# Rounded three-product units in the last block, a tenth extra expert tile, idle products in waits, later loads of masks and memory

### What is the reference?

```python
# first_block, each of two layers: mixer, then experts
x = x + g_m * y                      # attention (layer 0) or short convolution (layer 1)
x = x + g_f * ec_moe(modulate(x, norm_ffn[l], sh_f, sc_f), router_w[l],
                     moe_w_gate[l], moe_w_up[l], moe_w_down[l])
# ec_moe: every expert takes its 32 best tokens
aff = softmax(h @ w_router); g, idx = top_k(aff.swapaxes(1, 2), 32)
a = silu(xs @ w_gate[e]) * (xs @ w_up[e]);  y = (a @ w_down[e]) * g     # each matrix 1024 x 1024
# second_block
h = rmsnorm_2(x, norm_mix_g)
hm = mlstm_chunkwise(...); y_m = sigmoid(o_pre) * rmsnorm_2(hm, m_out_g)        # 512 wide
o_a = causal_block_attention(q, k, v); y_a = rmsnorm_2(o_a, a_out_g)            # 512 wide
x = x + concatenate([y_m, y_a]) @ w_out                                         # 1024 x 1024
mem_n = rmsnorm_2(mem, norm_mem_g)
q = rmsnorm_2((rmsnorm_2(x, norm_x_g) @ wq_x), xq_norm_g)                       # 1024 x 512
k, v = split(mem_n @ wkv_x); o = attention(q, rmsnorm_2(k), v)                  # 4 heads of 128
x = x + o @ wo_x                                                                # 512 x 1024
x = x + square(relu(rmsnorm_2(x, norm_ffn_g) @ w_ff1)) @ w_ff2
```

### What was edited?

Five things are changed. (1) out2, qx and ox are split into rounded value (ACT) and remainder (DVE), as are the rows that they multiply, and PE takes three float32r products for each plain one. `LATE` numbers these units: eight halves of out2, two of qx, four halves of ox. The splits are placed between the steps of the attentions, the out2 halves for hm move from the sixth and eighth step of attention "b" and behind it to the seventh and behind it, and the norm of the cross keys (kx) moves into attention "b". (2) Each layer has a tenth extra tile of expert 1, in two halves in two places. To make room, `take_w` is dropped, the weighted picks being formed per expert. (3) PE runs products that nobody reads in the routing waits (2, 5 and 1 of 512 columns) and five of 256 columns ahead of the conv block's rows. (4) The loads of memory and of the mask tables go behind the first two input units of the last block instead of ahead of them. (5) The gate of the expert outputs has its own tile.

```diff
+       [(("qx", _u), 0, 8) for _u in range(2)] + [(("ox", _u), 0, 4) for _u in range(4)]
+
+LATE_BEHIND = [(), (), (), (), (0,), (1,), (2,), (3,), (), (4, 6), (5, 7), (5, 7), (9,), (9,)]
 
 
...
             pass
         ring = sb("ring", [P, SLOTS, UNIT])
+        with nc.sbuf_tensor("table_split", [P, TABLE_COLS + 3072], F32R) as table_split:
+            pass
         table = sb("table", [P, TABLE_COLS + 3072])
...
@@ -435,7 +445,33 @@
         spare = [ring[:, (base[2] + i) % SLOTS, :] for i in range(SLOTS - TAIL)]
         mem_raw, mem_n, memT = carve(spare[0], 0, TT, D), carve(spare[1], 0, TT, D), carve(spare[2], 0, KD, SEQ)
         kx, vx = carve(spare[3], 0, TT, 512), carve(spare[3], 4, TT, 512)
-        part2 = mem_raw
+        part2 = carve(S, 39, TT, D)
+        at_free = TABLE_COLS / 256.0
+        TBR, HTR = table_split[:, :], hT_split[:, :, :]
+        spare_hi = [ring_split[:, (base[2] + i) % SLOTS, :] for i in range(3)]
+        hm_hi, hm_lo = HTR[:, 0:4, :], carve(TBR, at_free + 8, 4, SEQ)
+        oa_hi, oa_lo = HTR[:, 4:8, :], carve(TBR, at_free, 4, SEQ)
+        h3_hi, h3_lo = HTR, carve(TBR, at_free + 4, KD, SEQ)
+        ox_hi, ox_lo = carve(scratch_split[:, :], 44, 4, SEQ), carve(TBR, at_free, 4, SEQ)
+        late_read = {}
+
+        def late_hi(n):
+
+            if n >= 12:
+                return HTR[:, 4 * (n % 2):4 * (n % 2) + 4, :]
+            kk = LATE[n][2]
+            tile_, half = {8: (2, 0), 9: (0, 0), 10: (1, 0), 11: (1, 1)}.get(n, (n % 2, n % 4 // 2))
+            v = spare_hi[tile_][:, half * 1024:half * 1024 + kk * 256]
+            return v.rearrange("p (k n) -> p k n", k=kk)
+
+        def late_signal(n, kind):
+
+            return sig(("query_" if LATE[n][0][0] == "qx" else "late_") + kind)
+
+        def late_unit(n, tensor):
+
+            key, k0, kk = LATE[n]
+            return tensor[:, seating(seat[key])[0], k0 * 256:(k0 + kk) * 256].rearrange("p (k n) -> p k n", k=kk)
...
+        def whole(tile_):
+            return tile_[:, 0:D], tile_[:, D:2 * D]
...
+            if isinstance(e, int) and e == 1 and s < EXTRA - 1:
+                return whole(extra[l][s]), extra_landed[s], 16 * (l + 1)
+            if isinstance(e, int) and e == 1 and s == EXTRA - 1:
+                return two_halves, extra_landed[s], 32 * (l + 1)
...
+        def pe_late(pe, n, name, h, rows=None, ts=range(TT), bank=None):
+
+
+            key, k0, kk = LATE[n]
+            if 0 in ts:
+                late_signal(n, "split").take(pe)
+                T = tile(pe, name, bank=bank)
+            else:
+                T = banks[place[name][0]]
+            hi, lo = late_hi(n), late_unit(n, ring_split)
+            whole_bank = len(ts) == TT
+            for i, (ht, wt) in enumerate(((h[0], hi), (h[0], lo), (h[1], hi))):
+                for k2 in range(0, kk, 2):
+                    if rows and i != 1:
+                        sig(rows[i // 2]).take(pe)
+                    for t in ts:
+                        for k in (k2, k2 + 1):
+                            mm = nc.tensor.matmul(T[:, t * 256:t * 256 + 256], ht[:, k, t * P:(t + 1) * P], wt[:, k, :],
+                                                  start=(i + k == 0 and t == ts[0]), stop=(i == 2 and k == kk - 1),
+                                                  skip_group_check=True)
+            if TT - 1 in ts:
+                done(name, mm)
+                late_read[n] = (full[place[name][0]], place[name][1])
+                release[seat[key]] = late_read[n]
...
+            pe.wait_ge(free[3], turns[3])
+
+            def keep_clock(n):
+
+                for _ in range(n):
+                    nc.tensor.matmul(banks[3][:, :], ident, x[:, 0, 0:512], start=True, stop=True)
+
+            keep_clock(2)
...
+            keep_clock(5)
...
+            keep_clock(1)
...
-            sig("diag_ready").take(pe)
             for b in range(4):
                 T = tile(pe, f"n1.{b}")
+                if b == 0:
+                    for _ in range(5):
+                        nc.tensor.matmul(T[:, 0:256], ident, x[:, 0, 0:256], start=True, stop=True)
+                    sig("diag_ready").take(pe)
...
-                elif i in (6, 8):
-                    u = i // 2 - 3
+                elif i == 7:
                     for b in range(2):
                         copied(pe, f"hmT.{b}")
-                    pe_natural(pe, ("out2", u), f"out2m.{u}", hT, KD, 256, last=False, ks=range(4))
+                    pe_late(pe, 0, "out2m.0", (hm_hi, hm_lo))
 
             def score2(T, i):
                 h, t = i // 2, i % 2
@@ -1173,13 +1251,12 @@
...
             pe_attend(pe, "b", 8, lambda i: i % 2 + 1, score2,
                       lambda i, b: kv[:, b, (i // 2) * 256 + P:(i // 2) * 256 + 256], beside_attention)
-            for u in range(2, 4):
-                pe_natural(pe, ("out2", u), f"out2m.{u}", hT, KD, 256, last=False, ks=range(4))
+            for u in range(1, 4):
+                pe_late(pe, u, f"out2m.{u}", (hm_hi, hm_lo))
             sig("oa_ready").take(pe)
             pe_turn_rows(pe, "oaT", oa, 4)
             for u in range(4):
-                pe_natural(pe, ("out2", u), f"out2.{u}", hT, KD, 256, ks=range(4, KD),
-                           need="oaT" if u == 0 else None)
+                pe_late(pe, 4 + u, f"out2.{u}", (oa_hi, oa_lo), ("oa_hi", "oa_lo") if u == 0 else None)
                 if u == 1:
                     sig("kx_ready").take(pe)
...
-                pe_natural(pe, ("qx", u), f"qx.{u}", hT, KD, 256, need="n3" if u == 0 else None)
+                pe_late(pe, 8 + u, f"qx.{u}", (h3_hi, h3_lo), ("h3_hi", "h3_lo") if u == 0 else None)
...
-            for b in range(2):
-                copied(pe, f"oxT.{b}")
             for u in range(4):
-                pe_natural(pe, ("ox", u), f"ox.{u}", oxT, 4, 256)
+                pe_late(pe, 10 + u, f"ox.{u}", (ox_hi, ox_lo), ("ox_hi", "ox_lo") if u == 0 else None)
...
                         step(V.tensor_tensor(aff, aff, bc(ss[:, 0:2].unsqueeze(2), [P, 2, NEXP]), ALU.mult))
-                        for t in range(TT):
-                            ins = V.tensor_tensor(take_w[:, t, :, :], take_p[:, t, :, :],
-                                                  bc(aff[:, t, :].unsqueeze(2), [P, NEXP, CAP]), ALU.mult)
-                        step(ins)
                     if not first:
                         v.wait_ge(rep_turned, e + e0)
                     for j in range(4):
-                        ins = V.tensor_copy(w_rep[:, :, j, :], take_w[:, :, e, :])
+                        ins = V.tensor_tensor(w_rep[:, :, j, :], take_p[:, :, e, :],
+                                              bc(aff[:, :, e].unsqueeze(2), [P, TT, CAP]), ALU.mult)
...
+            def rest_of_turned(name, given, lo, hi, mod, tiles, last=None):
+
+                for b in tiles:
+                    T = product(v, f"{name}.{b}")
+                    sig(given).take(v)
+                    for k in (2 * b, 2 * b + 1):
+                        ins = V.scalar_tensor_tensor(out=lo[:, k, :], in0=T[:, k % 2 * SEQ:(k % 2 + 1) * SEQ],
+                                                     scalar=mod(k)[0], in1=hi[:, k, :], op0=ALU.mult, op1=ALU.subtract)
+                        if k % 2 == 0:
+                            step(ins)
+                    empty(v, f"{name}.{b}", ins)
+                    if last:
+                        give(last, V.tensor_copy(st[:, 248:249], ident[:, 0:1]))
+
+            def rest_late(n):
+                key = LATE[n][0]
+                q, filled, _ = seating(seat[key])
+                v.wait_ge(landed[q], 16 * filled)
+                late_signal(n, "hi").take(v)
+                done_ = late_signal(n, "split")
+                done_.give(V.tensor_tensor(late_unit(n, ring_split), late_unit(n, ring), late_hi(n), ALU.subtract))
+                v.wait_ge(done_.sem, done_.given)
...
@@ -1942,19 +2045,46 @@
                         sums(i - 1)
                     if i >= 3:
                         outs(i - 3)
-
+                    beside[name](i)
+
+            def beside_b(i):
+                if i == 1:
+                    rest_of_turned("hmT", "hm_hi", hm_lo, hm_hi, plain("m_out_g_2"), range(2))
+                elif i == 2:
+                    for n in range(2):
+                        copied(v, f"kvx.{n}")
+                    norm4_sums(kx, sq2, 0)
+                elif i == 3:
+                    norm4_sums(kx, sq2, 1)
+                    norm4_means()
+                elif i == 4:
+                    rest_late(0)
+                elif i == 5:
+                    give("kx_ready", norm4_scaled(kx))
+                    rest_late(1)
+                elif i == 6:
+                    rest_late(2)
+                elif i == 7:
+                    rest_late(8)
+                elif i == 8:
+                    rest_late(3)
+
+            beside = {"b": beside_b, "c": lambda i: None}
             attend("b")
```

(169 more changed lines are left out.)

11 lines of the change are left out of this document (4 added, 7 removed).

### Where does the old version spend its time?

The page is one execution under the profiler, slowest core; times in us unless marked ns, Lnnn a source line. Parts: engine busy times, 40 slices in busy tenths (PEclk is TensorE's granted clock), DMA queues, the critical chain, the costliest instruction groups (busy, mean ns, idle before and its releaser), DMA issues.

```text
span 1676.9 us, 29699 instructions
## 1 busy us (share of the span) xinstructions
PE 1334.8 (80%) x12432; PEld 902.8 (54%) x12432; DVE 547.2 (33%) x1175; ACT 348.4 (21%) x616; POOL 27.9 (2%) x54
## 2 busy tenths in 40 slices
PE   4899996776676675789877667667667999899999
PEld 3798583432233232389734323223234888779997
DVE  2575664111000010147531101001013674455554
ACT  2412531000000000053400000000003332344443
POOL 2020100000000000000000000000000000000000
PEclk8999997988878778799989887787778999999999
DMA  9988798999999999994799999999999541355540
GB/s 341 356 278 305 257 404 359 418 422 422 422 422 422 422 422 422 413 360 163 268 381 417 422 422 422 422 422 422 421 421 390 197 133 33 126 176 181 195 152 26
DMA packets 145646, 548.36 MB, mean 327 GB/s; under 512 B 9711, under 2 KB 77713, under 8 KB 96297
## 3 DMA queue, kind: packets, MB, share of 16 engines
q1 hardware_dynamic: 142928, 542.97, 82.5%
q10 hardware_dynamic: 1080, 3.64, 0.6%
q0 software_dynamic: 1568, 0.77, 0.4%
HBM read 546.29 MB, written 1.05 MB: 326 GB/s over the span
## 4 chain that ended last, share of the span: by engine, by line
PE 44%; DMA 43%; DVE 7%; ACT 2%; issue 2%; SPq 1%; DVEq 0%; ACTq 0%
DMA ring<-in_moe_w_up 33%; PE bank L700 8%; DMA ring<-in_moe_w_down 7%; PE bank L526 6%; PE bank L804 6%; PE bank L566 5%; PE bank L1227 5%; PE bank L827 2%; PE bank L595 2%; DMA ring<-in_ada_w 1%; DMA ring<-in_w_in 1%; DMA ring<-in_attn_w_in 1%; DVE ring_split L1548 1%; PE bank L715 1%; PE bank L1156 1%
## 5 line engine op out<-in xcount | busy, mean ns | idle before, releaser
L804 PE MATMUL bank<-ring,scratch 128*32 128x256 f32 x3840 | 302.5, 467 | 144.3 <-DMA ring<-in_moe_w_up 100.8
L804 PEld LDWEIGHTS bank<-ring,scratch 128*32 128x32 f32 x3840 | 134.4, 129 | 296.8 <-DMA ring<-in_moe_w_up 153.9
L827 PE MATMUL bank<-ring,scratch 128*32 128x256 f32 x2016 | 159.9, 469 | 49.6 <-DMA ring<-in_moe_w_down 35.5
L1504 DVE COPY scratch<-bank 128x256 f32<-128x256 f32 x32 | 13.6, 424 | 432.9 <-PE bank L813 432.9
L700 PE MATMUL bank<-scratch_split,ring_split 128*128 128x256 f32 x1248 | 151.4, 283 | 3.7 <-DVE ring_split L1548 3.7
L700 PEld LDWEIGHTS bank<-scratch_split,ring_split 128*128 128x128 f32 x1248 | 150.5, 191 | 5.3 <-DVE ring_split L1548 4.1
L827 PEld LDWEIGHTS bank<-ring,scratch 128*32 128x32 f32 x2016 | 68.2, 132 | 135.0 <-DMA ring<-in_moe_w_down 63.3
L1548 DVE TENSOR_TENSOR ring_split<-ring,ring_split 128x2048 fp32r<-128x2048 f32 x48 | 110.1, 2293 | 75.8 <-ACT ring_split L2125 75.7
L2112 ACT ACTIVATE scratch<-bank 128x256 f32<-128x256 f32 x32 | 12.3, 383 | 485.0 <-PE bank L804 485.0
L526 PE MATMUL bank<-ring,hT 128*128 128x256 f32 (+1 forms) x512 | 111.7, 377 | 1.3 <-DVE hT L1315 0.7
L2125 ACT CAST ring_split<-ring 128x2048 fp32r<-128x2048 f32 x48 | 91.4, 1906 | 57.2 <-PE bank L1227 36.7
(11 more groups left out here) (443 smaller groups left out, 1441.1 us busy)
## 6 DMA issues: line engine op xcount, KB each, us to landing
ring<-in_moe_w_down SPq DMA_DIRECT2D x126, 1024.0 KB, 26.5
ring<-in_moe_w_gate SPq DMA_DIRECT2D x120, 1024.0 KB, 24.9
ring<-in_moe_w_up SPq DMA_DIRECT2D x120, 1024.0 KB, 26.7
ring<-in_ada_w SPq DMA_DIRECT2D x48, 1024.0 KB, 9.0
ring<-in_w_ff SPq DMA_DIRECT2D x32, 1024.0 KB, 5.3
ring<-in_conv_w_in SPq DMA_DIRECT2D x12, 1024.0 KB, 12.5
ring<-in_attn_w_in SPq DMA_DIRECT2D x10, 1024.0 KB, 11.2
ring<-in_w_in SPq DMA_DIRECT2D x7, 1024.0 KB, 11.8
```

The costliest lines, as they stand in the source:

```text
L804: mm = nc.tensor.matmul(GU[32 * j:32 * j + 32, m * 256:(m + 1) * 256], xs[:, k % 2, 16 * k - k % 2 * 16:16 * k - k % 2 * 16 + 32], W[:, (k ...
L827: mm = nc.tensor.matmul(Y[32 * g:32 * g + 32, 0:256], actT[:, b, 32 * j:32 * j + 32], W[:, b * D + g * 256:b * D + (g + 1) * 256], start=( ...
```

### How fast was the old version?

| what | value |
| --- | --- |
| time, median of 3 runs | 1679.03 us (1678.18 to 1682.02) |
| the profiled execution's own time | 1678.73 us, span 1676.9 us |
| PE, weight load, DVE, ACT busy | 80%, 54%, 33%, 21% of the span |
| HBM read | 546.29 MB, mean 326 GB/s over the span |
| granted PE clock, mean | 0.886 |
| chain that ended last | PE 44%, DMA 43%, DVE 7% |

### What happened to the run time?

New time over old: 0.9959, so close to no change.

The changed kernel takes 1672.16 us (median of 11 runs, 1665.59 to 1677.06) against 1678.78 us for the kernel before (11 runs): a ratio of 0.9959, 95% interval 0.9948 to 0.9971. That is 6.6 us saved where 14 were forecast, or half of it. The profiled executions span 1670.0 and 1676.9 us, so their difference, 6.9 us, is close to that of the medians and can be divided by stage.

The account below looks back on a forecast made before the run. DMA was taken to bound the two expert stages, PE the part behind them. Experts 6, rounding 6, later loads 1.4 and conv block idle products 0.6 sum to 14 us saved, 1665 us; range 1657 to 1674 us.

Parts of the forecast that it names:

- the experts' gain: Both expert stages: a tenth tile and idle products, which keep PE's clock up, together save most of 6.9 us, 6 us.
- two terms of 6 us: Expert stages: 6 us from tenth tile and idle products; last block: 6 us from rounding out2, qx and ox.
- a third: Ahead of the conv block: idle products give perhaps 0.6 us.
- the tenth tile: First expert of each layer: DMA gets 1.05 MB, 2.5 us, to move per pause; with idle products, 6 us saved.
- 6 of the 10.1 us from rounding: out2, qx and ox: eight units at 1.26 us save 10.1 us of PE time, of which 6 us remain.
- about 4 us of the 10 back as waits: Before out2, qx and inside the attentions: ACT and DVE work returns about 4 us as waits.
- the later memory loads: First input unit: its weights no longer queue behind memory and masks, saving 1.4 us of a 1.7 us wait.
- The strongest way to the other side: DVE order, late memory and idle products delaying routing cost 10 us in last block, 4 elsewhere: 1682 us; slower: 0.04.
- the rival's price: Last block: 10 us of waits, in the strongest way to the other side.

### Why was the prediction half right?

**The direction was right, the size was twice too large.** The forecast was 1665 us, 14 us saved; measured were 1672.2 us and 6.6 us. The main cause of the measured gain is the idle products: put into the kernel before alone they took it to a ratio of 0.9972 (0.9959 to 0.9986), and the changed kernel without them was left at 0.9987 (0.9973 to 1.0002), against 0.9959 with everything. That is about 4.7 of the 6.6 us. The forecast had given them 0.6 us of their own, ahead of the conv block, and a share of the experts' gain; ahead of the conv block alone they brought 2.7 us (from layer 0's last expert output to the first product behind the turned rows it took 12.94 us before and 10.24 us after). What the other changes brought together, 0.13% in the kernel without idle products, is not clear of zero. That 1672.2 us lies inside the stated 1657 to 1674 us is therefore partly luck: two terms of 6 us failed, and a third was larger than forecast.

**How the idle products pay.** Before, PE was busy for 0.07 of the 4 us ahead of the conv block's rows and for 1.45 of 5 us late in the routing, and its granted clock fell to 0.50, which is the lower of its two levels (1.2 of 2.4 GHz). The 32 products that turn the conv block's rows then took 6.53 us, with idle products 3.84 us; the first 128 products of expert 0 in layer 1 took 9.59 us, with idle products 7.11 us. The stretch from layer 0's last expert output to layer 1's first went from 153.0 to 146.7 us, back to 152.0 us with the idle products taken out. In all six executions with idle products it took 146.2 to 150.2 us. The Trainium skill, "TensorE: Matmul & The Clock Gate", section "What's actually happening", says that the clock follows how busy PE has been and that the same kernel finds its slow matmuls ending at other points from run to run; the traces agree: with the same idle products those 128 products took 7.11, 8.55 or 8.80 us.

**Wrong: the tenth tile.** The step was that a tenth tile gives DMA 2.5 us to move in each pause, so that with the clock most of 6.9 us, 6 us, would be gained in the experts. The pause at layer 0's first expert did vanish (333 and 270 GB/s became 412 and 397); in layer 1 it did so in the profiled execution (267 and 238 became 408 and 424), but stayed in three others with ten tiles and idle products (233 to 275 GB/s). But an extra tile is used once. When expert 1 has been read, only the 12 ring tiles hold weights, and DMA cannot be more than 12 tiles ahead; whatever lead it had beyond that it loses there. It showed as a new dip to 284 and 322 GB/s from expert 1 to expert 2, and layer 0's experts ended no sooner (711.9 against 711.3 us). With nine extra tiles and all else of the change the kernel took 1672.38 us, ratio 0.9968 (0.9955 to 0.9982), whose interval holds the 0.9959 with ten; the dip was gone there too, 423 and 412 GB/s. From first to last output layer 0 took 417.1 to 417.6 us in three executions with nine tiles and 417.6 to 419.4 us in five with ten. In the profiled execution of the changed kernel even the 1.7 us by which expert 0 ended sooner in layer 0 were gone by expert 4: from the one output to the other it took 91.0 us with ten tiles, 88.9 us before. So the runs show that the dip comes with the tenth tile; that the cap of 12 tiles makes it is read from the order of the issues, as no run changed the size of the ring.

**Wrong: 6 of the 10.1 us from rounding.** The price of a unit was right (half units went from 3.46 us to between 2.75 and 2.86 us). The step that failed is "about 4 us of the 10 back as waits": nearly all, 9.7 us, came back. With out2, qx and ox plain again the kernel took 1672.28 us, and the part from the unit ahead of attention b to the first unit of the feed-forward's second matrix (ff2) 131.9 us, with rounding 132.0 us. Stage by stage:

- Queries: 3.1 us gained, a little more than the 2 x 1.26 us forecast.
- Causal attention and out2: 8 x 0.63 = 5.0 us less work, 0.4 us more time. PE's idle time there rose from 67.4 - 65.8 = 1.6 to 67.8 - 62.9 = 4.9 us, and behind a wait of 2.0 us the clock fell, so that the first rounded half unit took 4.4 us instead of 2.83. ACT makes PE wait: it runs two table loads of 1.28 us and the weight roundings in order between exponentials. With the root that needs the loads moved behind attention, the stretch stayed at 67.95 us, and without DVE's weight remainders at 67.7 us: taking one load off one engine only hands the wait to the next in line. Which set of moves would free the 5 us was not tried, nor what it costs by itself that only one half unit, instead of two, now stands between the late steps of attention.
- Cross-attention output: 2.5 us less work, 0.8 us more time, and 1.6 us more in the feed-forward's first two units. There DVE held the last residual sum behind 2.3 us of feed-forward weight remainders and four row remainders, PE waited 3.0 us, and its clock fell (the first feed-forward unit took 7.24 us instead of 5.65). With the weight remainders of out2, qx and ox left out, the whole part from the unit ahead of attention b to the first ff2 unit was 2.7 us shorter, and the first feed-forward unit (ff1.0) was back at 5.48 us, but the 3.0 us wait stayed.

**Right: the later memory loads.** The forecast was 1.4 us. From the last expert output to the first input unit it took 5.74 us before and 4.33 us after, and the kernel without idle products, where the loads were as late, also had 4.33 us. PE waited 1.4 and 1.5 us for the unit's weights in the two executions with the early loads, and not at all in the six with the late ones. Yet the stretch took 6.0, 6.1 and 6.5 us in three of these six, at a granted clock of 0.50 to 0.55; so the loads open the way and the clock can close it again.

**The strongest way to the other side** was 10 us of waits in the last block, 4 us elsewhere and memory too late. Its sum does not come out: 10 and 4 us against 14 leave the time of before, 1679 us, and not 1682 us. The last block did give back 9.7 of the 10.1 us, nearly the rival's price for it. But memory arrived in time (the stretch up to the memory unit ahead of attention b was 0.3 us shorter), and the idle products delayed little: in layer 0 the ranking's scan came at 271.07 instead of 270.82 us, and the first pick of rows at 273.74 instead of 273.75 us.

### What carries over to other kernels?

An extra buffer that is used once lets a transfer run ahead only until that buffer is consumed: count the tiles that stay, and look for the pause one stage later before booking the gain. Work taken off a busy engine pays only where the engines that prepare its operands, in their own order, are not next in line; list for each stage what stands in ACT's and DVE's order ahead of the step that the bottleneck waits for. And where PE waits for short steps of other engines just before a dense stretch, idle products in the wait are cheap, and here they were the change's main gain.

### What did the runs show of the hardware that was not expected?

A wait of 2 to 3 us can cost twice, as PE's next products run at the lower clock. Behind the 2.0 us wait the granted clock was 0.65 and 24 products took 4.4 us instead of 2.83; they took 4.5, 4.5 and 5.2 us in three other executions with this wait, and about 2.9 us in the one without it. Behind the 3.0 us wait the clock was 0.70, then 0.82, and 48 products took 7.24 instead of 5.65 us, in three other executions 7.07 to 7.19 us. In the execution of the kernel without weight remainders the same 3.0 us wait left them at 5.48 us and the clock at 1.00, so it does not happen each time.

The feed-forward has two paces at a granted clock of 1.00. From the first unit of its second matrix (ff2) to the end it took 171.6 to 171.7 us in three executions, the profiled ones of the kernels before and after among them, and 168.7 to 168.8 us in the other five, with nothing changed there. Two single executions can so differ by 2.9 us; what sets the pace is open.

The two table loads took 1.28 us each, and the whole way from the first load to the next exponential 1398.20 - 1395.28 = 2.92 us. The Trainium skill, "ScalarE: Activation LUTs", section "What ACT_TABLE_LOAD costs", gives about 1283 ns for the load, which agrees, and 1380 ns more of drain, about 2.66 us in total for a switch. Here the first load began 0.02 us behind the end of the copy before it, and no drain shows; the measurement decides.
